# In the levels of a gated linear recurrence, the update of k is issued by VectorE and no longer by GpSimd

## The edit

The 28 multiplications of k leave GpSimd's program. VectorE issues each of them, same shape and same operands, behind the masked copy and ahead of the update of q, and signals `k_updated` itself. TensorE's program is as before.

```diff
         @block.gpsimd
-            for n, step in enumerate(LEVEL_ORDER):
-                h = step[-1]
-                if step[0] == "base":
-                    pool.wait_ge(prep_done, h + 1)
-                    pool.wait_ge(step_mm, n + 1)
-                    k2, f2 = (b[:, h, :].rearrange("p (b two) -> p b two", two=2) for b in (kbuf, fbuf))
-                    pool.tensor_tensor(k2, k2, f2[:, :, 1:2].to_broadcast([P, T // 2, 2]), ALU.mult).then_inc(k_updated, 1)
-                else:
-                    m = step[1]
-                    pool.wait_ge(updated, before(step))
-                    pool.wait_ge(k_updated, before(step))
-                    pool.wait_ge(step_mm, n + 1)
-                    tm = block_products(h, m).rearrange("p (b two) -> p b two", two=2)
-                    ke = pairs(kbuf[:, h, :], m)[:, :, 0, :]
-                    pool.tensor_tensor(ke, ke, tm[:, :, 1:2].to_broadcast([P, T // (2 * m), m]), ALU.mult).then_inc(k_updated, 1)
...
         @block.vector
                 elif kind == "base":
...
-                    q2, f2 = (b[:, h, :].rearrange("p (b two) -> p b two", two=2) for b in (qbuf, fbuf))
+                    k2, q2, f2 = (b[:, h, :].rearrange("p (b two) -> p b two", two=2) for b in (kbuf, qbuf, fbuf))
+                    dve.tensor_tensor(k2, k2, f2[:, :, 1:2].to_broadcast([P, T // 2, 2]), ALU.mult).then_inc(k_updated, 1)
                     dve.tensor_tensor(q2, q2, f2[:, :, 0:1].to_broadcast([P, T // 2, 2]), ALU.mult)
                     dve.tensor_tensor(t2buf[:, h, :].unsqueeze(2), f2[:, :, 0:1], f2[:, :, 1:2], ALU.mult).then_inc(updated, 1)
                 elif kind == "level":
...
                     if m == 2:
                         dve.wait_ge(k_updated, before(step))
+                    ke = pairs(kbuf[:, h, :], m)[:, :, 0, :]
+                    dve.tensor_tensor(ke, ke, tm[:, :, 1:2].to_broadcast([P, nb, m]), ALU.mult).then_inc(k_updated, 1)
                     dve.tensor_tensor(qo, qo, tm[:, :, 0:1].to_broadcast([P, nb, m]), ALU.mult)
```

## The program it belongs to

```python
f = lb + (1.0 - lb) * sigmoid(fz)          # decay, one per token and key channel
k = (1.0 - lb) * sigmoid(-fz)
q = silu(q)
# for each head, over the 1024 tokens t:
#   S_t = diag(f_t) S_{t-1} + k_t v_t^T
#   o_t = S_t^T q_t
o_a = rmsnorm(o) * silu(gz)
mix = concat([o_a, o_b]) @ w_out           # o_b comes from the RG-LRU
x = x + gate * rmsnorm(mix)
# then router, 32 experts (silu(x w1) * (x w3)) w2, weighted sum, rmsnorm
```

## The kernel as it stood

| What | Value |
|---|---|
| Time, median of 3 runs | 1274.42 us (1273.36 to 1275.06) |
| Profiled execution: its own time, its span | 1275.35 us, 1273.4 us |
| PE busy over the span | 1155.9 us, 91% |
| DVE busy over the span | 933.6 us, 73% |
| ACT busy over the span | 682.7 us, 54% |
| POOL busy over the span | 253.2 us, 20% |
| Chain that ended last, by engine | PE 80%, DVE 11%, ACT 3%, DMA 3%, issue 2% |
| k update, base step (L562), POOL | 4 times, mean 2649 ns, 10.6 us |
| k update, level (L570), POOL | 24 times, mean 1162 ns, 27.9 us |
| q update, level (L1101), DVE | 24 times, mean 992 ns, 23.8 us |
| POOL's k updates near 323 us | start 323.23 and last 1.55; start 325.02 and last 1.29 us |
| POOL's k updates near 353 us | start 353.42 and last 1.36; start 355.21 and last 1.30 us |
| DVE's two steps behind them, m = 2 | start 327.03 and 329.07 us |
| Last block product of the last level, DVE | start 456.39, lasts 0.15 us |
| Granted TensorE clock, 320 to 330 / 330 to 340 / 340 to 350 / 350 to 360 us | 0.85 / 0.81 / 1.00 / 0.88 |

### One profiled run, no edit

The page is one execution under the profiler, slowest core; times in us unless marked ns, Lnnn a source line. Parts: engine busy times, 40 slices in busy tenths (PEclk is TensorE's granted clock), DMA queues, the critical chain, the costliest instruction groups (busy, mean ns, idle before and its releaser), DMA issues.

```text
span 1273.4 us, 14278 instructions
## 1 busy us (share of the span) xinstructions
PE 1155.9 (91%) x5282; PEld 896.3 (70%) x5282; DVE 933.6 (73%) x974; ACT 682.7 (54%) x628; POOL 253.2 (20%) x182
## 2 busy tenths in 40 slices
PE   4899998999889989999779999999999999999930
PEld 1377765764556677788758888888888888888830
DVE  4857767457774375676769889888888888888828
ACT  3564554112120041333358778877878778877835
POOL 0000000012122210000112333233332333333100
PEclk9899998999899998999779999999999999999975
DMA  9703221432120012221599999999999999999536
GB/s 353 241 1 129 69 99 34 164 134 66 34 99 1 5 65 83 83 83 67 226 365 361 371 386 382 378 382 370 381 379 374 374 379 383 388 385 392 219 133 278
DMA packets 53111, 289.56 MB, mean 227 GB/s; under 512 B 11104, under 2 KB 14416, under 8 KB 40656
## 3 DMA queue, kind: packets, MB, share of 16 engines
q1 hardware_dynamic: 37984, 250.19, 51.4%
q0 software_dynamic: 13904, 34.62, 7.5%
q10 hardware_dynamic: 1184, 4.21, 0.8%
HBM read 280.57 MB, written 25.20 MB: 240 GB/s over the span
## 4 chain that ended last, share of the span: by engine, by line
PE 80%; DVE 11%; ACT 3%; DMA 3%; issue 2%; SPq 0%; DVEq 0%; POOL 0%; POOLq 0%; ACTq 0%
PE banks L1442 19%; PE banks L1444 19%; PE banks L1443 19%; PE banks L1474 9%; PE banks L1555 4%; PE banks L1712 2%; DVE buf L962 2%; PE banks L1421 1%; DMA buf<-in_consts 1%; PE banks L1632 1%; PE banks L1729 1%; PE banks L1524 1%; DVE buf L1410 1%; PE banks L1531 1%; DVE buf L974 1%
## 5 line engine op out<-in xcount | busy, mean ns | idle before, releaser
L1241 DVE TENSOR_TENSOR m_lo<-buf,w_hi 128x2048 fp32r<-128x2048 f32 x192 | 433.5, 2286 | 56.4 <-ACT w_hi L825 56.4
L825 ACT ACTIVATE w_hi<-buf 128x2048 fp32r<-128x2048 f32 x192 | 360.0, 1915 | 3.5 <-DMA buf<-in_w 1.9
L1442 PE MATMUL banks<-w_hi,x_hi 128*128 128x512 f32 x512 | 203.7, 398 | 4.7 <-DVE x_lo L1331 4.7
L1444 PE MATMUL banks<-w_hi,x_lo 128*128 128x512 f32 x512 | 201.1, 393 | 0.0
L1443 PE MATMUL banks<-m_lo,x_hi 128*128 128x512 f32 x512 | 200.7, 392 | 0.0
L1442 PEld LDWEIGHTS banks<-w_hi,x_hi 128*128 128x128 f32 x512 | 97.3, 190 | 24.8 <-DVE x_lo L1331 5.3
L1474 PE MATMUL banks<-buf,buf 128*128 128x512 f32 x256 | 112.9, 595 | 0.0
L1444 PEld LDWEIGHTS banks<-w_hi,x_lo 128*128 128x128 f32 x512 | 96.8, 189 | 20.7
L1443 PEld LDWEIGHTS banks<-m_lo,x_hi 128*128 128x128 f32 x512 | 97.0, 189 | 19.5
L1442 PE MATMUL banks<-w_hi,g_hi 128*128 128x512 f32 x256 | 103.8, 406 | 1.9 <-DVE g_lo L1335 1.9
L1444 PE MATMUL banks<-w_hi,g_lo 128*128 128x512 f32 x256 | 101.3, 396 | 0.0
(11 more groups left out here) (264 smaller groups left out, 1972.4 us busy)
## 6 DMA issues: line engine op xcount, KB each, us to landing
buf<-in_w SPq DMA_DIRECT2D x96, 2048.0 KB, 10.3
buf<-in_w_ada POOLq DMA_DIRECT2D x13, 1024.0 KB, 6.0
buf<-in_w_in SPq DMA_DIRECT2D x6, 2048.0 KB, 10.4
buf<-in_w_ada SPq DMA_DIRECT2D x4, 2048.0 KB, 20.7
buf<-y_rows SPq DMA_DIRECT2D x8, 1024.0 KB, 12.8
buf<-in_x_t SPq DMA_DIRECT2D x2, 2048.0 KB, 13.4
buf<-in_w_out SPq DMA_DIRECT2D x2, 2048.0 KB, 10.5
buf<-in_x SPq DMA_DIRECT2D x8, 512.0 KB, 3.3
```

The costliest lines, as they stand in the source:

```text
L825: act.activation(w_hi[:, buf, :], m_raw[s][:, r, :], ACT.Copy).then_inc(hi_ready, 1)
L1241: dve.tensor_tensor(m_lo[s][:, r, :], m_raw[s][:, r, :], as32(w_hi[:, buf, :]), ALU.subtract).then_inc(lo_ready, 1)
L1442: mm(out_, xh, wh, start=first_, stop=False)
L1444: return mm(out_, xl, wh, start=False, stop=last_)
```

## On the chip

The kernel needs nearly the same time, 0.26% less.

| | before | after |
|---|---|---|
| Time, median of 16 runs each | 1274.64 us (1272.92 to 1275.85) | 1271.41 us (1269.61 to 1273.67) |
| Ratio after to before | | 0.9974, 95% interval 0.9967 to 0.9981 |
| Profiled execution: its own time, its span | 1275.35 us, 1273.4 us | 1273.67 us, 1271.7 us |
| DVE / POOL busy over the span | 933.6 / 253.2 us | 934.1 / 214.8 us |
| Chain that ended last: PE / DVE | 80% / 11% | 84% / 9% |

The kernel became 0.26% faster, 3.3 us with an interval of 2.4 to 4.2. The profiled execution of after is the slowest of its 16 runs, so its span shows less of the gain than the medians do.

A forecast was written before the change was run, and what follows sets the result against it. The prediction took TensorE to bound nearly the whole stretch of the levels. It counted 2.0 us less on the path from the two waits and 0.6 us from the clock, and forecast 1271.8 us, range 1268.6 to 1274.2.

The forecast's parts named there:

- clock term: Behind TensorE's two waits in the levels: 3 to 4 us more if the clock dips went; 0.6 us counted.
- Where TensorE waits: In the levels TensorE waits for VectorE only twice, 4.41 and 3.19 us, each behind an accumulation of the conditioning vector.
- What VectorE gets back: In the accumulations ahead of the two waits, VectorE gets 1.9 and 1.4 us back with GpSimd silent.
- The rival: In both accumulations the access pattern slows VectorE; each k update costs 1.1 us, 1277 us; slower by over 0.2% 0.06.
- What it pays: VectorE makes one k update before its signal to TensorE: about 0.6 us in a row of operations, 0.72 with tail.
- The net of the two waits: In TensorE's two waits in the levels: 1.2 us less in the first, 0.8 in the second, 2.0 on the path.
- The rest of the stage: Elsewhere the sum is zero: base steps end before the accumulation at 321, the last pair of levels keeps 0.6 us slack.

## Afterwards

### Why the prediction was right, and what its clock term missed

The main cause of the 3.3 us is that four of GpSimd's 28 updates of k no longer slow VectorE while TensorE waits for it. With these four alone on VectorE the kernel took 0.9971 of the time before; with the other 24 moved and these four left on GpSimd it took 0.9997; the change itself 0.9974. In the profiles 2.1 us are the shorter waits and 0.2 us the clock; the last microsecond is not located.

- **Where TensorE waits.** The prediction said that TensorE waits for VectorE in two places of the levels, each behind an accumulation of the conditioning vector, and that all else is hidden. The two opposite splits of the 28 updates show it: TensorE's waits in the levels were 3.09 and 2.38 us with the four moved, 4.41 and 3.19 us with the other 24 moved.
- **What VectorE gets back.** It said that the two accumulations would fall from 5.53 and 5.02 us to 3.6 us. Both took 3.61 us. Giving GpSimd idle work of the same shapes brought them back to 5.48 and 5.04 us and made the kernel 6.1 us slower than the changed one, so this is the two engines disturbing each other and not a dependency. The rival, that the access pattern is slow and nothing comes back, falls: the q update went from a mean of 992 to 683 ns with its pattern unchanged.
- **How the interference works.** In the trace of before, GpSimd's k update runs from 445.67 to 446.72 us, and VectorE's q update, begun inside it, ends 0.54 us after it:

```profile
445.67 1.05 POOL L570 TENSOR_TENSOR buf<-buf,buf 128x512 f32<-128x512 f32 x1 [7.58 <-PE banks L1555]
446.16 1.10 DVE L1101 TENSOR_TENSOR buf<-buf,buf 128x512 f32<-128x512 f32 x1
```

  That is about the 0.6 us that separates two such operations in a row, so it reads as waiting and not as slow running. With the idle work on GpSimd, a product of 8 columns took 1.02 us beside it and 0.15 alone, and a GpSimd operation begun inside a q update took 1.49 us instead of 1.05: either engine can be the one that waits. The masked copy of a level, which has its data in PSUM and only the mask in SBUF, is not caught: it took 810 ns in the mean before and 808 after. The Trainium skill's page "SBUF — State Buffer", section "Who interferes with whom", states that a VectorE instruction with two SBUF inputs contends with a GpSimd instruction that reads SBUF, that the port pair they share is an exclusive lock, and that the order of issue decides who blocks. The traces agree, by the figures just given.
- **What it pays.** VectorE now makes one k update before it signals TensorE, priced at 0.6 us; in the changed kernel the next operation started 0.60 to 0.65 us behind it. The net of the two waits was forecast at 2.0 us and measured 2.13: 4.41 to 3.09 us and 3.19 to 2.38 us.
- **The rest of the stage.** It was put at nothing. Both base steps still ended before the first accumulation: VectorE stood idle 1.23 us ahead of it. In the last pair of levels the last product ended at 454.93 us and the outputs started at 455.75: 0.8 us of slack, 0.6 forecast. From the end of the stretch with the two waits (TensorE's row sum at 368.40 us before, 365.82 after) to the outputs both kernels take 89.9 us.
- **The clock, where the size was off.** The prediction added 0.6 us for a clock that falls less behind shorter waits, without saying how it came to that size. In the two profiles it is 0.2: from the end of the first wait to the next pair of steps there went 10.89 us before and 10.41 after, from the end of the second to the next row sum 10.17 and 10.48. With four updates moved these stretches took 11.61 and 10.49 us although the waits were the same as in the changed kernel, so what a dip costs varies by a microsecond from one execution to another and one profile does not size it. Behind waits of 3.09, 2.38 and (with the k updates left out) 2.50 us the clock still fell, as expected; behind one of 1.78 us it did not, and there the stretch to the row sum took 8.82 us.

The sum by the profiles is 2.3 us between 321 and 369 us (2.1 of waits, 0.2 of clock), while the medians moved by 3.3 (2.4 to 4.2). That the time came out at 1271.4 us, against 1271.8 forecast, is therefore in part luck: a microsecond that the prediction has no term for made up for the smaller clock term. Without it the time would have been about 1272.3 us (1274.64 less 2.3), still inside the range.

The other microsecond stays open. The mean granted clock over the whole span was 0.9570 in 16 runs of the changed kernel and 0.9568 in 8 with four updates moved, but 0.9548 in 25 runs of before and 0.9549 in 12 with the four left on GpSimd. Among those 25 runs of one and the same kernel the time falls by 0.59 us for each 0.001 of this clock, so 0.002 would be worth about 1.2 us; this is a rough estimate, for the same slope among the 16 runs of the changed kernel is 2.0 us. The profiles show one place where the clock moves with the work unchanged: the heads' outputs behind the levels. From the first output of the first head to that of the fourth went 31.83 us before, at a granted clock of 0.89, 33.55 at 0.85 in the changed kernel and 30.73 at 0.94 with four updates moved. In the profiled execution of after, this stage gave back 1.7 us of what the levels had gained. The change cannot be said to raise or lower the clock there: the two kernels with the same waits lie on either side of the kernel before, and there is one profile of each.

### What to carry to other kernels

Work handed to GpSimd beside a busy VectorE is not free because GpSimd is idle: price it by what VectorE's operations with two inputs in SBUF lose meanwhile. Here that was nearly what doing the work on VectorE costs: with all 28 operations moved VectorE was busy 0.5 us more. Look for the gain only where a later engine waits for VectorE; four moves of 28 carried all of it that can be measured, and the other 24 were worth nothing (0.9997 of the time before, 0.9988 to 1.0005). A piece of a chain that takes three times as long as its neighbours (1.42 beside 0.50 us) is a sign of such a collision, and idle work on the suspected engine tests it without touching a dependency.

### What the runs showed of the hardware

A VectorE operation with two inputs in SBUF that is caught by a GpSimd operation pays what is left of it, however small it is itself: 0.87 us more for a product of 8 columns. Idle work on GpSimd slows no less than useful work: added to the changed kernel, 39.9 us of it (30.6 in the levels, 9.3 in the base steps) cost more (6.1 us) than the whole move had gained (3.3). Its profile shows 4.3 us of that in the stretch with the two waits, 49.87 us from row sum to row sum (321.57 to 371.44) where the changed kernel has 45.61: the idle work also caught VectorE's updates in the base steps, so that the first accumulation started late. Of the rest, 1.4 us stand between the two profiles before the levels begin, where the kernels do the same, so the profiles do not locate it.

Waits of nearly the same length do not cost the same. Behind the same 3.09 us of idle TensorE the next step took 2.45 us in one kernel and 3.75 us in another, and behind 6.23 us 3.37 us. The Trainium skill's page "TensorE: Matmul & The Clock Gate", section "What's actually happening", says that the observation is free-running, so that the moment of a change depends on where in it the first matmul lands; the spread here agrees with that.
